# Experts' down projection by seven half-size products, with operand sums formed on GpSimd

### Which function is being tuned?

```python
def expert_choice_ffn(h, w_router, w_gate, w_up, w_down):
    t = h.reshape(bsz * n, d)
    cap = max(1, EC_CAPACITY * t.shape[0] // N_EXPERTS)      # 128 latent, 32 context tokens per expert
    aff = softmax(t @ w_router)
    top_w, top_i = lax.top_k(aff.T, cap)
    xe = t[top_i]                                            # 16 experts
    hid = silu(einsum('ecd,edf->ecf', xe, w_gate)) * einsum('ecd,edf->ecf', xe, w_up)
    ye = einsum('ecf,efd->ecd', hid, w_down) * top_w[..., None]
    return zeros_like(t).at[top_i.reshape(-1)].add(ye.reshape(-1, d))
# in the layer: x = x + g2 * expert_choice_ffn(rms_norm(x) * (1 + sc2) + sh2)
```

### What does the change do?

The latents' down product, (128 tokens x 1024) by (1024 x 1024), is cut in 2 x 2 blocks of tokens, inner dimension and columns, and is computed by seven products of blocks (Winograd's form of Strassen's scheme) where eight are computed before. A product of blocks has 4 k tiles, 64 tokens and 512 columns. The seven run in four steps: two products at a time on the lower and upper 64 columns of TensorE, the seventh alone, cut in two column halves on both sides. GpSimd forms the four sums of blocks of the weights (128 x 2048 each) once slots 4 and 5 have landed, and the four sums of blocks of `hid` (128 x 256) after the last of `hid` is written. The modulation products of the first layer come behind these on GpSimd. `down_t3` overwrites a block of slot 5, so the context products use a fifth sum of `hid` for that block's share. ScalarE copies partial results from PSUM, and VectorE adds them up before the scaling, where it read the PSUM result directly before. Tiles of the loop move within `area`.

```diff
--- before.py
+++ after.py
@@ -150,7 +150,7 @@
 
         ada_w = yT[:, 4 * N:4 * N + 4096].rearrange("p (k c) -> p k c", k=KT)
         ada_rows = yT[:, 4 * N + 4096:8 * N].rearrange("p (g c) -> p g c", g=2)
-        ada_moe = ada_buffers(area[:, 13632:18752])
+        ada_moe = ada_buffers(area[:, 13376:18496])
         gs = sb("gs", [P, 3, 8, T])
         gate_gc, gate_eg, gate_neg, gate_gl = (chain[:, 2 + i // 2, 1 + i % 2, 0:8 * T].rearrange("p (j t) -> p j t", t=T)
                                                for i in range(4))
@@ -200,11 +200,26 @@
         xeL = [area[:, 1024 * i:1024 * i + 1024] for i in range(2)]
         QUARTERS, QW = P // CAPC, D // (P // CAPC)
         xeC = [area[:, 2048 + QW * i:2048 + QW * i + QW] for i in range(2)]
-        xeT = [area[:, 4096 + 1280 * i:5376 + 1280 * i].rearrange("p (k n) -> p k n", k=KT) for i in range(2)]
-        hid = area[:, 6656:7936].rearrange("p (k n) -> p k n", k=KT)
-        yeL = [area[:, 9216 + 1024 * i:10240 + 1024 * i] for i in range(2)]
-        yeC = [area[:, 11264 + QW * i:11264 + QW * i + QW] for i in range(2)]
-        sg = area[:, 13312:13632].rearrange("p (b n) -> p b n", b=2)
+        xeT = [area[:, 4608 + 1280 * i:5888 + 1280 * i].rearrange("p (k n) -> p k n", k=KT) for i in range(2)]
+        hid = area[:, 7168:8448].rearrange("p (k n) -> p k n", k=KT)
+        yeL = [area[:, 8448 + 1024 * i:9472 + 1024 * i] for i in range(2)]
+        yeC = [area[:, 10496 + QW * i:10496 + QW * i + QW] for i in range(2)]
+        sg = area[:, 11008:11328].rearrange("p (b n) -> p b n", b=2)
+
+        HK = KT // 2
+        LOW, HIGH = slice(0, 64), slice(64, P)
+        down = [ring[:, 4096 * i:4096 * i + 4096].rearrange("p (k f) -> p k f", k=KT) for i in (4, 5)]
+        down11, down21 = down[0][:, 0:HK], down[0][:, HK:KT]
+        down12, down22 = down[1][:, 0:HK], down[1][:, HK:KT]
+        down_t1, down_t2, down_t4 = (x.rearrange("p (k f) -> p k f", k=HK) for x in (
+            chain[:].rearrange("p a b n -> p (a b n)"), area[:, 2560:4608], area[:, 11328:13376]))
+        down_t3 = down12
+        hid_sums = LM[:].rearrange("p c n -> p (c n)")
+        hid_s1, hid_s2, hid_s3, hid_s4 = (hid_sums[:, 256 * i:256 * i + 256].rearrange("p (k n) -> p k n", k=HK) for i in range(4))
+        hid_ctx = hid_sums[:, 1024:1024 + HK * CAPC].rearrange("p (k n) -> p k n", k=HK)
+        hid11, hid12 = hid[:, 0:HK, LOW], hid[:, HK:KT, LOW]
+        hid21, hid22 = hid[:, 0:HK, HIGH], hid[:, HK:KT, HIGH]
+        moved, moved2 = area[LOW, 18496:18496 + BANK], g1b[LOW, 1, QW:2 * QW]
 
         ps = ctx.enter_context(nc.psum_tensor("ps", [P, 8 * BANK], F32))
         PAB = [ps[:, 0:N], ps[:, 4 * BANK:4 * BANK + N]]
@@ -216,6 +231,11 @@
         BACK = [ps[:, bank * BANK:(bank + 1) * BANK] for bank in (0, 2, 4)]
         PROD = [ps[:, bank * BANK:(bank + 1) * BANK] for bank in (1, 6, 5)]
         diag = [area[:, at:at + 1024].rearrange("p (k n) -> p k n", k=KT) for at in (4096, 5120)]
+        bank6_low, bank6_high = ps[LOW, 6 * BANK:7 * BANK], ps[HIGH, 6 * BANK:7 * BANK]
+        part6, part4 = ps[LOW, 7 * BANK:8 * BANK], ps[HIGH, 7 * BANK:8 * BANK]
+        part2_low, part2_high = ps[LOW, 5 * BANK:5 * BANK + QW], ps[HIGH, 5 * BANK:5 * BANK + QW]
+        part1, part5 = bank6_low, bank6_high
+        part3, part7 = bank6_low, bank6_high
 
         def chunks(ap):
             return ap.rearrange("p (c n) -> p c n", n=P)
@@ -301,6 +321,7 @@
         ep_arrive = [sem(f"ep_arrive{b}") for b in range(2)]
         ep_go = [{x: sem(f"ep_go_{x}{b}") for x in ("pe", "act", "dve")} for b in range(2)]
         scattered = [sem("scattered_lat"), sem("scattered_ctx")]
+        sums = [dict(zip(("combined", "hid_summed", "part_sb", "lat_added"), shared[4 * b:4 * b + 4])) for b in range(2)]
 
 
         SCAN, PREV, SEEN, last_of, visited, n = [], {}, {}, {}, {}, 0
@@ -1125,18 +1146,32 @@
                         gather_T(1 - b)
                         pe.wait_ge(E["hid_sb"], KT)
 
-                        for half in range(2):
-                            arrived(4 + half)
-                            at = (6 + half) * BANK
-                            for k in range(KT):
-                                last = mm(ps[:, at:at + BANK], hid[:, k, 0:CAPL], slot(4 + half)[:, k, :],
-                                          start=(k == 0), stop=(k == KT - 1))
-                        last.then_inc(E["ye_ps"], 1)
+                        def products(*parts):
+                            for k in range(HK):
+                                for dst, left, right in parts:
+                                    last = mm(dst, left[:, k], right[:, k], start=(k == 0), stop=(k == HK - 1))
+                            last.then_inc(E["ye_ps"], 1)
+
+                        pe.wait_ge(sums[b]["combined"], 1)
+                        arrived(4)
+                        arrived(5)
+                        products((part2_low, hid12, down21[:, :, 0:QW]), (part2_high, hid12, down21[:, :, QW:BANK]))
+                        pe.wait_ge(sums[b]["hid_summed"], 1)
+                        products((part1, hid11, down11), (part5, hid_s1, down_t1))
+                        pe.wait_ge(sums[b]["combined"], 3)
+                        pe.wait_ge(sums[b]["hid_summed"], 2)
+                        products((part6, hid_s2, down_t2), (part4, hid22, down_t4))
+                        pe.wait_ge(sums[b]["combined"], 4)
+                        pe.wait_ge(sums[b]["hid_summed"], 4)
+                        pe.wait_ge(sums[b]["part_sb"], 4)
+                        products((part3, hid_s4, down22), (part7, hid_s3, down_t3))
+                        pe.wait_ge(sums[b]["hid_summed"], 5)
                         for k in range(KT):
                             for j in range(QUARTERS):
                                 at = QW * (j % 2)
-                                last = mm(ps[CAPC * j:CAPC * j + CAPC, 3 * BANK:3 * BANK + QW], hid[:, k, CAPL:CAP],
-                                          slot(4 + j // 2)[:, k, at:at + QW], start=(k == 0), stop=(k == KT - 1))
+                                tokens = hid_ctx[:, k - HK] if k >= HK and j >= 2 else hid[:, k, CAPL:CAP]
+                                last = mm(ps[CAPC * j:CAPC * j + CAPC, 3 * BANK:3 * BANK + QW], tokens,
+                                          down[j // 2][:, k, at:at + QW], start=(k == 0), stop=(k == KT - 1))
                         last.then_inc(E["ye_ps"], 1)
                         if l + 1 < DEPTH:
                             pe.wait_ge(E["ada_sum"], 2)
@@ -1410,6 +1445,14 @@
                         act.wait_ge(ep_go[1 - b]["act"], 1)
                         act.sem_clear(ep_go[1 - b]["act"])
                         modulate(1 - b)
+                        act.wait_ge(E["ye_ps"], 1)
+                        f(moved2, part2_high, ACT.Copy).then_inc(sums[b]["part_sb"], 1)
+                        act.wait_ge(E["ye_ps"], 2)
+                        f(yeL[b][LOW, 0:BANK], part1, ACT.Copy).then_inc(sums[b]["part_sb"], 1)
+                        f(yeL[b][HIGH, BANK:D], part5, ACT.Copy).then_inc(sums[b]["part_sb"], 1)
+                        f(moved, part5, ACT.Copy).then_inc(sums[b]["part_sb"], 1)
+                        act.wait_ge(sums[b]["lat_added"], 1)
+                        f(yeL[b][HIGH, 0:BANK], yeL[b][LOW, BANK:D], ACT.Copy).then_inc(sums[b]["part_sb"], 1)
                         act.drain().then_inc(ep_arrive[b], 1)
                 meet(act, "act")
 
@@ -1839,10 +1882,27 @@
                         dve.wait_ge(ep_go[1 - b]["dve"], 1)
                         dve.sem_clear(ep_go[1 - b]["dve"])
                         modulate(1 - b)
-                        dve.wait_ge(E["ye_ps"], 1)
-                        v.scalar_tensor_tensor(out=yeL[b], in0=ps[:, 6 * BANK:8 * BANK], scalar=cur[:, b, 0:1],
+                        low1, low2, high1, high2 = yeL[b][LOW, 0:BANK], yeL[b][LOW, BANK:D], yeL[b][HIGH, 0:BANK], yeL[b][HIGH, BANK:D]
+                        added, part_sb = sums[b]["lat_added"], sums[b]["part_sb"]
+                        dve.wait_ge(E["ye_ps"], 3)
+                        dve.wait_ge(part_sb, 2)
+                        v.tensor_tensor(low2, part6, low1, ALU.add).then_inc(added, 1)
+                        dve.wait_ge(added, 1)
+                        v.tensor_tensor(low1[:, 0:QW], part2_low, low1[:, 0:QW], ALU.add).then_inc(added, 1)
+                        v.tensor_tensor(low1[:, QW:BANK], low1[:, QW:BANK], moved2, ALU.add).then_inc(added, 1)
+                        dve.wait_ge(part_sb, 5)
+                        v.tensor_tensor(low2, low2, moved, ALU.add).then_inc(added, 1)
+                        dve.wait_ge(E["ye_ps"], 4)
+                        dve.wait_ge(added, 4)
+                        v.tensor_tensor(low2, part3, low2, ALU.add).then_inc(added, 1)
+                        v.tensor_tensor(high1, part7, high1, ALU.add).then_inc(added, 1)
+                        dve.wait_ge(added, 6)
```

(24 more changed lines are left out.)

### What did one profiled run look like?

The page is one execution under the profiler, slowest core; times in us unless marked ns, Lnnn a source line. Parts: engine busy times, 40 slices in busy tenths (PEclk is TensorE's granted clock), DMA queues, the critical chain, the costliest instruction groups (busy, mean ns, idle before and its releaser), DMA issues. The chain is left out here.

```text
span 3741.5 us, 54535 instructions
## 1 busy us (share of the span) xinstructions
PE 3569.4 (95%) x22775; PEld 2542.8 (68%) x22775; DVE 1096.1 (29%) x2516; ACT 852.3 (23%) x1947; POOL 575.0 (15%) x444
## 2 busy tenths in 40 slices
PE   7999999999699999999979999999997999999996
PEld 3667667554478877887847667665445887888784
DVE  3546545112511111111136546540233111111112
ACT  3434443013200000000044434421241000000001
POOL 0211220001212322232220210200110111011000
PEclk8999999999799999999989999999997999999998
DMA  6220220142377877887440220201425777777775
GB/s 244 83 80 17 75 79 8 34 168 101 121 264 276 273 263 254 274 276 262 169 147 26 78 68 25 78 22 66 155 91 177 258 269 252 261 254 268 252 265 184
DMA packets 337571, 609.80 MB, mean 163 GB/s; under 512 B 14248, under 2 KB 89390, under 8 KB 336272
## 3 DMA queue, kind: packets, MB, share of 16 engines
q1 hardware_dynamic: 321696, 564.58, 42.9%
q0 software_dynamic: 15744, 43.26, 5.3%
HBM read 555.30 MB, written 53.56 MB: 163 GB/s over the span
## 5 line engine op out<-in xcount | busy, mean ns | idle before, releaser
L1114 PE MATMUL ps<-area,ring 128*128 128x160 f32 x8192 | 1125.4, 300 | 5.1 <-DMA ring<-in_w_up_dram 5.1
L1114 PEld LDWEIGHTS ps<-area,ring 128*128 128x128 f32 x8192 | 1118.1, 191 | 12.0 <-issue 12.0
L657 PE MATMUL ps<-ring 128*128 128x512 f32 (+1 forms) x1440 | 528.4, 525 | 2.1 <-POOLq L371 2.1
L1132 PE MATMUL ps<-ring,area 128*128 128x512 f32 x1024 | 447.8, 595 | 0.0
L657 PEld LDWEIGHTS ps<-ring 128*128 128x128 f32 x1440 | 272.3, 191 | 256.2 <-issue 245.3
L1408 ACT ACTIVATE area<-ps 128x160 f32<-128x160 f32 x256 | 77.7, 303 | 1523.8 <-PE ps L1114 1523.8
L1837 DVE TENSOR_TENSOR area<-ps,area 128x160 f32<-128x160 f32 x256 | 83.1, 325 | 1049.3 <-ACT area L1408 1049.3
L1132 PEld LDWEIGHTS ps<-ring,area 128*128 128x128 f32 x1024 | 191.9, 190 | 234.4 <-issue 231.9
L1964 POOL DMA_INDIRECT xres<-area,curi x64 | 102.3, 1599 | 1138.8 <-DVE area L1843 1093.2
L620 PE MATMUL ps<-cst,area 128*128 128x128 f32 x1420 | 196.0, 285 | 84.4 <-DMA area<-xnorm,curi 18.8
L1007 PE MATMUL ps<-area,ring 128*128 128x512 f32 x600 | 270.9, 600 | 2.7 <-POOLq L371 2.7
(11 more groups left out here) (299 smaller groups left out, 3594.5 us busy)
## 6 DMA issues: line engine op xcount, KB each, us to landing
ring<-in_w_gate_dram SPq DMA_DIRECT2D x64, 2048.0 KB, 7.9
ring<-in_w_up_dram SPq DMA_DIRECT2D x64, 2048.0 KB, 12.8
ring<-in_w_down_dram SPq DMA_DIRECT2D x64, 2048.0 KB, 14.9
ring<-in_w_ada_dram SPq DMA_DIRECT2D x20, 2048.0 KB, 8.2
ring<-in_w_in_dram SPq DMA_DIRECT2D x48, 512.0 KB, 5.3
area<-xres SPq DMA_DIRECT2D x40, 512.0 KB, 5.4
xres<-area SPq DMA_DIRECT2D x23, 512.0 KB, 2.6
area<-cumulated SPq DMA_DIRECT2D x8, 1280.0 KB, 5.9
```

What stands on the lines that cost most here:

```text
L657: last = mm(dst[:, a:b], hw[:, j, k, :], hT[:, k, a:b], start=(k == 0), stop=(k == KT - 1))
L1114: last = mm(ps[:, at:at + CAP], slot(2 * half + i)[:, k, P * (m % 4):P * (m % 4) + P], xeT[b][:, k, :], start=(k == 0), stop=(k == KT - 1))
L1132: last = mm(ps[:, at:at + BANK], hid[:, k, 0:CAPL], slot(4 + half)[:, k, :], start=(k == 0), stop=(k == KT - 1))
```

### What were the times without the change?

| | |
|---|---|
| time, median of 3 | 3744.71 us (3743.06 to 3751.19) |
| profiled execution, time / span | 3743.42 us / 3741.5 us |
| busy: TensorE / weight loads / VectorE / ScalarE / GpSimd | 95% / 68% / 29% / 23% / 15% |
| granted TensorE clock, mean | 0.975 |
| granted TensorE clock, 1300 to 1500 us (expert loop, layer 0) and 3300 to 3500 us (layer 1) | 1.00, 1.00 |
| TensorE busy in those 200 us | 200.00 us, 200.00 us |
| GpSimd busy in those 200 us | 46.01 us, 19.75 us |
| latent down products, line 1132, whole run | 1024 records, 447.8 us |
| context down products, line 1138, whole run | 2048 records, 117.1 us |
| VectorE scaling of the latents' result, line 1843 | 32 instructions, 1284 ns each |

### What did the forecast say?

TensorE was taken as the bound: 1.75 us less an expert, 56 us over 32, less 0.1 to 0.2 us an expert for joints and about 2 us at each layer's end, gave 3697 us, a gain of 48; range 3686 to 3750.

### Faster or slower?

Change in run time: -1.2%.

| | before | after |
|---|---|---|
| time, median | 3746.24 us (3743.06 to 3751.19, 4 runs) | 3700.23 us (3697.16 to 3702.39, 4 runs) |
| span of the profiled execution | 3741.5 us | 3697.1 us |
| TensorE busy, 1100 to 1800 us (layer 0's experts) | 700.00 us | 699.46 us |
| GpSimd busy, the same 700 us | 184.82 us | 482.46 us |
| down weights, issue to landing, median over both halves, 1060 to 1840 us | 13.0 us | 14.6 us |

The ratio is 0.9877, with a 95% interval of 0.9864 to 0.9889: 46 us faster.

What follows compares the result with a forecast made beforehand.

Steps and rivals of the forecast that it cites:

- TensorE is the bound, so its time is the kernel's time: Expert loop: TensorE never stops, so a microsecond off its down products is one off the end, for each of 32 experts.
- Two 64-column products stream side by side, at the price of one; 12.2 us: Latents' down products: paired products on different column groups run together, costing 12.2 us, 1.75 us less an expert.
- 0.1 to 0.2 us an expert lost at joints: TensorE in each expert: four more joints between products take 0.1 to 0.2 us off the gain.
- The four weight sums take 18 us, the five small ones 3.5: GpSimd's added work in each expert: four weight sums of about 4.5 us each, 18 us, and five small sums, 3.5 us.
- The sums run from 17 to 35.5 us of the expert, with 2 us to spare: GpSimd, from the expert's start: weight sums run 17 to 35.5 us; TensorE wants the first pair at about 38.
- three terms behind them: Before the weight sums: slots freed about 1 us later, down weights landed at about 16 us, gathers out at 13 us.
- The margin: GpSimd's sums ahead of TensorE's need in each expert: some 2 us left.
- Just in time: First layer: modulation products end near 49 us, TensorE wants them at 52, and the weight load behind them just makes it.
- 2 us at each layer's end: End of each layer: VectorE's longer combination costs about 2 us.
- The strongest way to the other side: Weights or sums some 4 us later: TensorE waits 2 to 3 us every expert, about 3780 us; slower had chance 0.21.

### Why was the prediction right, and where its steps missed?

The prediction was 3697 us, a gain of 48; measured were 3700.23 us and a gain of 46. The main cause: the latents' down product is 14 full steps of TensorE in place of 16, 12.18 us in place of 13.93 in each of 32 experts, and the GpSimd work that pays for it is hidden.

- **TensorE is the bound, so its time is the kernel's time.** Right. TensorE was busy 700.00 of 700 us in the first layer's experts before, and 699.46 of 700 after, so nothing else absorbed the gain.
- **Two 64-column products stream side by side, at the price of one; 12.2 us.** Right: 12.18 us. The kernel before with its eight products split in such pairs, and no sums, took 3746.17 us against 3746.63 us, so the form gives nothing and having seven products instead of eight gives it all. With the two products of a pair issued one after the other the kernel took 3772.52 us, slower than before, so the overlap is needed. The Trainium skill's page "TensorEngine Tiling (Array Packing)", section "Key Properties", says that different tiles can run weight loads and matmuls in parallel; the trace agrees, with paired records 0.01 us apart.
- **0.1 to 0.2 us an expert lost at joints.** Right. The joint from the transposes to the first product grew from 1.17 to 1.29 us. An expert of the second layer takes 51.93 us against 53.56, 1.63 less, which is 52 us over 32.
- **The four weight sums take 18 us, the five small ones 3.5.** Right: 4 x 4.53 = 18.1 and 3.5 to 3.6 us. The Trainium skill's "GPSIMD Engine Reference", section "Elementwise — side-by-side cycle accounting", gives 4497 ns for such an instruction of 2048 float32 elements; the trace shows 4529.
- **The sums run from 17 to 35.5 us of the expert, with 2 us to spare.** The times were right (17.2 to 35.4 from the issue of the down load), in part by luck, since three terms behind them missed. The slots were not freed 1 us later: down is issued 0.34 us after the start of the product that follows the context products, before (1440.28 and 1439.94) and after (1426.46 and 1426.12). The second half of down lands about 17 us after the first half's issue and not at 16 (15.6 in the same stretch of the kernel before), and these two misses cancel. GpSimd's gathers end at 16.7 us and not at 13 (13.1 before): its scatter of the latents starts at 1426.98, 0.5 us behind the issue of down, where it started 2.3 us ahead of it before (1438.02 against 1440.28). That costs nothing because the weights land 0.4 us after the gathers' end; weights that came sooner could have started the sums only some 0.4 us sooner. That the weights land later because scatter and gathers now fall beside them may be the reason; no run tested it.
- **The margin.** It is 1.6 to 1.8 us by the trace, but not in every expert (in the second of each layer the first sum starts 18.4 us after the issue), and not a free one in the first layer. With the sums 1.4 us later the second layer lost 1.3 us in one expert and next to nothing in the others, and the first waited 1.1 us on average, 3724.89 us in all: later modulation products put their weight load closer to the down load (1.78 us ahead, not 2.68), whose second half then lands later (17.3 us after its own issue, not 16.4). "Just in time" was said of the modulation load; that its lateness would come back through the down load was not.
- **2 us at each layer's end.** This step was mis-sized. TensorE's idle time behind the first layer's experts grew from 13.97 to 17.46 us, 3.5 more, and from the last product to the end of the kernel it is 39.7 us against 36.8, 2.9 more. The kernel before scaled the latents' result while TensorE did the context products and had its first scatter out early (3702.74, before TensorE's end at 3704.7); now VectorE's scaling starts at 3656.61, behind eight additions, and both scatters are issued after TensorE's end at 3657.4. The sum is 32 x 1.63 = 52.2, less 6.4, or 45.8 us; the spans differ by 44.4.
- **The strongest way to the other side: sums 4 us later, waits of 2 to 3 us, 3780 us.** It did not happen, and its price was too low. With the sums 4.6 us later TensorE waited 2.7 to 4.9 us in 30 of the 32 experts, 103 us in all, but the kernel took 3836.6 us, 136 more: behind such a wait of 2.96 us the granted clock was 0.57 for 4 us, some 1.7 us lost, and 18 of the 30 experts lost 1.5 us or more beyond their wait. A wait was priced by its length alone.

The place of the modulation products behind the sums is a condition of the gain. With them first, the rest unchanged, TensorE waited 6.7 to 7.3 us in 15 experts of the first layer and the kernel took 3834.48 us.

What stays open: that the nearer modulation load delays the down weights was read from the traces and not forced in a run of its own. The strongest sign is the kernel with the sums 4.6 us later, where the lead varied from expert to expert: the first sum started 18.4 to 19.3 us after the issue of down where the modulation load was 1.78 us ahead (five experts), and 17.1 to 17.4 where it was 3.1 to 3.5 us ahead (seven). Why the granted clock fell behind some waits of about 3 us and not behind others (2.96 and 3.13 us) is open too.

### What carries over to other kernels?

A product scheme with fewer block products pays on a full TensorE by nearly the streamed steps it removes (here 1.63 us an expert of 1.75); count steps of the whole array, check first that half-width products of the kernel run in pairs, and give the sums to an engine whose work ends before the operands are wanted. Measure that margin by delaying the engine a little, in every stage of the kernel: a later engine also issues later loads, which can eat the margin from the other side. Price a wait of TensorE of some microseconds at more than its length, since the clock may fall behind it, and look for the cost of a longer combination at the ends of the loop, where nothing covers it.

### What did the hardware show that was not expected?

Two column groups overlapped though the program issued their products one after the other: 14.58 us for what would be 24.5 in sequence and is 12.18 alternated.

VectorE and GpSimd held each other up. The same add of VectorE (line 1894) with both inputs in SBUF took 0.68 us in the second layer, where GpSimd was idle, and 1.75 in the first, where it was adding; the one with an input in PSUM (line 1889) took 0.68 in both. Durations (min/median/max) of the two in the changed kernel, then the timeline:

```profile
L1894 DVE TENSOR_TENSOR area<-area x32: 676/1214/1755, 1053.9 to 3651.8; 64x512 f32<-64x512 f32 x32
```

```profile
L1889 DVE TENSOR_TENSOR area<-ps,area x32: 681/683/685, 1052.5 to 3650.4; 64x512 f32<-64x512 f32 x32
```

```profile
1420.40 1.40 POOL L1947 TENSOR_TENSOR area<-area 128x512 f32<-128x512 f32 x1
...
1420.60 1.75 DVE L1894 TENSOR_TENSOR area<-area 64x512 f32<-64x512 f32 x1
...
1421.88 1.06 POOL L1948 TENSOR_TENSOR area<-area 128x256 f32<-128x256 f32 x1
```

VectorE's add ended at 1422.35, 0.55 us after GpSimd's at 1421.80, and GpSimd's next, of 0.73 us elsewhere, took 1.06. The Trainium skill's "SBUF — State Buffer", section "SBUF: two separate sides", describes a port pair that the two engines hold for a whole instruction in turn, also for a VectorE instruction with two SBUF inputs; the trace agrees. It cost nothing here: VectorE was ready for the next product's result in time (0.29 us idle before it in this expert, against 1.36 in the second layer).
